# Keys by transposes of the staged keys, edge columns on GpSimd, the transposed mix copied by ScalarE, and new steps in the loop

**Profiler page.** The page is one execution under the profiler, slowest core; times in us unless marked ns, Lnnn a source line. Parts: engine busy times, 40 slices in busy tenths (PEclk is TensorE's granted clock), DMA queues, the critical chain, the costliest instruction groups (busy, mean ns, idle before and its releaser), DMA issues.

```text
span 488.9 us, 7030 instructions; the slowest of 8 cores (485.2 to 488.9 us)
## 1 busy us (share of the span) xinstructions
PE 406.6 (83%) x2413; PEld 201.2 (41%) x2413; DVE 223.8 (46%) x319; ACT 211.0 (43%) x396; POOL 82.6 (17%) x76
## 2 busy tenths in 40 slices
PE   0249388988768587678889999999998999999995
PEld 0246254433234243334444544444443444444442
DVE  0233176985286678936975433334441201222222
ACT  4643127754775989825864433333330110011111
POOL 0700052949114404040110001100000000000000
PEclk9978789999878857979999999999998999999999
DMA  7999999850579996039999902999902022222121
GB/s 205 239 173 176 200 164 179 212 88 1 86 117 166 264 168 107 0 66 193 283 183 192 202 5 42 146 170 165 167 1 87 1 86 87 86 87 82 49 85 43
DMA packets 14098, 61.77 MB, mean 126 GB/s; under 512 B 2384, under 2 KB 4976, under 8 KB 9456
## 3 DMA queue, kind: packets, MB, share of 16 engines
q0 software_dynamic: 5728, 35.88, 45.3%
q1 hardware_dynamic: 8336, 25.45, 16.5%
HBM read 87.75 MB, written 9.45 MB: 199 GB/s over the span
## 4 chain that ended last, share of the span: by engine, by line
PE 66%; DMA 11%; DVE 9%; issue 6%; ACT 5%; POOL 2%; DVEq 0%; SPq 0%; ACTq 0%; POOLq 0%
PE ps L574 23%; PE ps L559 23%; DMA XA<-w_kv_p 9%; PE ps L332 5%; PE ps L423 5%; PE ps L355 4%; DMA STG<-x_p 2%; DVE XB L821 1%; PE ps L435 1%; DVE XB L852 1%; DVE XB L850 1%; PE ps L386 1%; ACT STG L608 1%; ACT RF L585 1%; DVE STG L831 1%
## 5 line engine op out<-in xcount | busy, mean ns | idle before, releaser
L574 PE MATMUL ps<-XB,XA 128*128 128x512 bf16 x512 | 112.4, 383 | 2.0 <-DVE XA L971 2.0
L574 PEld LDWEIGHTS ps<-XB,XA 128*128 128x128 bf16 x512 | 50.4, 99 | 64.0 <-issue 4.7
L971 DVE TENSOR_TENSOR XA<-STG 128x512 bf16<-128x512 f32 x64 | 44.2, 692 | 64.5 <-ACT STG L730 64.5
L730 ACT ACTIVATE STG<-ps 128x512 f32<-128x512 f32 x64 | 38.0, 597 | 69.6 <-PE ps L559 68.8
L559 PE MATMUL ps<-RC,RD 128*128 128x512 bf16 x256 | 55.6, 379 | 0.0
L981 DVE SCALAR_TENSOR_TENSOR STG<-ps,stat,RF 128x1024 f32<-128x1024 f32 x7 | 9.0, 1284 | 85.3 <-ACT stat L754 85.3
L750 ACT ACTIVATE STG<-ps 128x1024 bf16<-128x1024 f32 x7 | 7.2, 1023 | 89.8 <-PE ps L574 89.8
L559 PEld LDWEIGHTS ps<-RC,RD 128*128 128x128 bf16 x256 | 25.0, 98 | 30.2
L423 PE MATMUL ps<-XA,RD 128*128 128x512 bf16 x128 | 30.8, 400 | 1.3 <-DVE RD L778 0.7
L332 PE MATMUL ps<-RC,XA 128*128 128x512 bf16 x128 | 31.5, 409 | 0.1
L559 PE MATMUL ps<-RC,XA 128*128 128x512 bf16 x128 | 28.1, 379 | 1.7 <-DVE RC L878 1.7
(11 more groups left out here) (207 smaller groups left out, 609.8 us busy)
## 6 DMA issues: line engine op xcount, KB each, us to landing
XB<-w_down_p POOLq DMA_DIRECT2D x8, 1024.0 KB, 22.7
XA<-mod_w_p POOLq DMA_DIRECT2D x5, 1024.0 KB, 13.4
XB<-mod_w_p POOLq DMA_DIRECT2D x4, 1024.0 KB, 13.4
RD<-w_up_p POOLq DMA_DIRECT2D x4, 1024.0 KB, 18.6
STG<-x_scratch SPq DMA_DIRECT2D x8, 512.0 KB, 4.0
y<-STG SPq DMA_DIRECT2D x7, 512.0 KB, 2.6
RD<-mod_w_p POOLq DMA_DIRECT2D x3, 1024.0 KB, 30.4
STG<-x_p SPq DMA_DIRECT2D x1, 2048.0 KB, 10.9
```

Of the source, the lines that this page charges most:

```text
L574: ins = pe.matmul(PS[t % 4][:, hf * 512:(hf + 1) * 512], lhsT=actT[:, c, t * 128:(t + 1) * 128], rhs=wdn[:, c, hf * 512:(hf + 1) * 512], s ...
L730: act.activation(out=RL[n % 4], in_=bank(n % 4 if n < 12 else n % 8), func=AF.Relu).then_inc(f_relu, 1)
L971: dve.tensor_tensor(out=actT[:, c, th * 512:th * 512 + 512], in0=rl, in1=rl, op=ALU.mult).then_inc(f_act, 1)
```

**Starting point.**

- median of 3 runs: 490.61 us (490.25 to 491.43)
- profiled execution, its own time: 490.43 us
- its span (slowest core, core 0): 488.9 us
- granted TensorE clock, mean over the span: 0.929
- PE / PEld busy: 406.6 (83%) / 201.2 (41%) us
- DVE / ACT / POOL busy: 223.8 (46%) / 211.0 (43%) / 82.6 (17%) us

**Task.**

```python
h = rmsnorm(x, g_pre_mix[l]) * (1.0 + scale1) + shift1
z = h @ w_in[l]
q, k, v, lx, lg = jnp.split(z, [...], axis=-1)
attn = latent_attention(rope_2d(q), rope_2d(k), v, ctx_k, ctx_v, attn_sink[l])   # prompts: context_attention(q, k, v, sink)
xc = centred_conv(lx, conv_w[l], conv_b[l])                  # 4 taps over time
a_f, u_f = rglru_coeffs(xc, ...)                             # a = exp(c r log_sigmoid(lam)), u = sqrt(1 - a^2) i xc
hs_f, hl_f = lru_scan(a_f, u_f, h0_f, reverse=False)         # h = a_t h + u_t; a_b, u_b: reversed
lru = (hs_f + hs_b).astype(x.dtype) * jax.nn.gelu(lg)
mix = jnp.concatenate([attn, lru], axis=-1) @ w_out[l]
x = x + gate1 * rmsnorm(mix, g_post_mix[l])
h2 = rmsnorm(x, g_pre_mlp[l]) * (1.0 + scale2) + shift2
f = jnp.square(jax.nn.relu(h2 @ mlp_w_up[l])) @ mlp_w_down[l]
x = x + gate2 * rmsnorm(f, g_post_mlp[l])
return x, k, v, jnp.stack([hl_f, hl_b], axis=1)
```

**Patch.** The transposed keys (rotations 0 and 1) are no longer projected: TensorE transposes the f32 keys staged by ScalarE, and this stands behind the eight projections of keys and values. The edge columns of the convolution's input, and the zeroing of the decay at sequence borders, go from VectorE to GpSimd. The copy of the transposed mix to SBUF goes from VectorE to ScalarE, two steps behind the transposes. The steps of rotations, modulation, recurrence chunks and output projections are new.

```diff
--- before.py
+++ after.py
@@ -40,11 +40,11 @@
 ROPE = [(0, 0), (1, 0)] + [(th, jj) for th in range(2) for jj in range(1, 5)]
 
 ROPE_BUF = [0, 1, 2, 0, 1, 2, 3, 2, 3, 2]
-RP_AT = {0: 6, 2: 7, 4: 8, 7: 9}
-RP_DVE = {t + 1: j for t, j in RP_AT.items()}
+RP_AT = {0: 6, 1: 7, 8: 8, 9: 9}
+RP_DVE = {t + 2: j for t, j in RP_AT.items()}
 NORM_OFF = 6
-MIXT_OFF = 13
-MIXC_OFF = 13
+MIXT_OFF = 12
+MIXC_OFF = 14
 
 MB_IDX = {4: 0, 5: 1, 10: 2, 11: 3}
 
@@ -70,17 +70,17 @@
 NSTEP = NU + MIXC_OFF + 1
 
 
-BASE = {1: 6, 2: 32, 3: 46}
-LRU_AT = {'lx0': -23, 'lx1': -23, 'edges': -23, 'conv0': -22, 'tap0': -15, 'tap1': -13, 'tap2': -11, 'xcb': -22, 'gate0': 2, 'gate1': 2, 'a0': 3, 'a1': 6, 'gate2': 3, 'a2': 4, 'gate3': 6, 'sqrt': 9, 'ux': 10, 'u': 11, 'scan0': 16, 'scan1': 17, 'sum': 9}
+BASE = {1: 7, 2: 33, 3: 47}
+LRU_AT = {'lx0': -23, 'lx1': -22, 'edges': -20, 'conv0': -21, 'tap0': -19, 'tap1': -13, 'tap2': -11, 'xcb': -16, 'gate0': 1, 'gate1': 2, 'a0': 3, 'a1': 9, 'gate2': 4, 'a2': 6, 'gate3': 9, 'sqrt': 12, 'ux': 10, 'u': 12, 'scan0': 16, 'scan1': 17, 'sum': 11, 'edge2': 7}
 STEPS = [[] for _ in range(NSTEP)]
 for _what, _off in LRU_AT.items():
     for _c in range(1 if _off >= 0 else 2, 4):
         STEPS[BASE[_c] + _off].append((_what, _c))
 
-MOD_AT = {5: 4, 12: 5, 15: 6, 23: 7, 41: 8, 43: 9, 53: 10, 66: 11}
+MOD_AT = {6: 4, 12: 5, 16: 6, 27: 7, 36: 8, 47: 9, 50: 10, 52: 11}
 MOD_DVE = {t + 1: n for t, n in MOD_AT.items()}
 
-PRE = [("lx", n) for n in range(4)] + [("rp", j) for j in range(2)] + [("kv", t) for t in range(8)] + [("gate", n) for n in range(8)] + [("rp", j) for j in range(2, 6)] + [("lg", m) for m in range(8)]
+PRE = [("lx", n) for n in range(4)] + [("kv", t) for t in range(8)] + [("rp", j) for j in range(2)] + [("gate", n) for n in range(8)] + [("rp", j) for j in range(2, 6)] + [("lg", m) for m in range(8)]
 
 GEN = []
 for _t in range(NSTEP):
@@ -349,11 +349,17 @@
 
             th, jj = ROPE[j]
             out = bank(BANK[("rp", j)])
-            wt, col, row = (wkv, 0, 0) if jj == 0 else (wq, (jj - 1) * 128, 256 + (jj - 1) * 128)
             pe_before(pe, ("rp", j))
+            if jj == 0:
+                pe.wait_ge(kv_cp, 4 * th + 4)
+                for t in range(4):
+                    ins = pe.transpose(out=out[:, t * 128:(t + 1) * 128], in_=KVS[4 * th + t][:, 0:128], identity=identf[:])
+                ins.then_inc(rp_mm, 1)
+                return
+            wt, col, row = wq, (jj - 1) * 128, 256 + (jj - 1) * 128
             for k in range(8):
                 pe.matmul(out, lhsT=wt[:, k, col:col + 128], rhs=hT[:, k, th * 512:(th + 1) * 512], start=k == 0, stop=False)
-            pe.wait_ge(bias_ok, 2 if jj == 0 else 3)
+            pe.wait_ge(bias_ok, 3)
             pe.matmul(out, lhsT=ROWB[:, row:row + 128], rhs=ONES, start=False, stop=True).then_inc(rp_mm, 1)
 
         def pe_lx(pe, c, th):
@@ -464,8 +470,7 @@
             pe.wait_ge(d_wkv, 16)
             pe_bias_row(pe, wkv, 6, 256)
             pe.wait_ge(ones_ok, 1)
-            for j in range(2):
-                pe_rp(pe, j)
+            pe.wait_ge(bias_ok, 2)
             for t in range(NTT):
                 pe_before(pe, ("kv", t))
                 for k in range(8):
@@ -474,6 +479,8 @@
             pe.wait_ge(d_wq, 16)
             pe.wait_ge(bias_ok, 1)
             pe_bias_row(pe, wq, 7, 512)
+            for j in range(2):
+                pe_rp(pe, j)
             pe.wait_ge(d_gatew, 16)
             for r in range(4):
                 pe_gates(pe, 0, r)
@@ -514,13 +521,13 @@
                         pe_gemc2(pe, MOD_AT[t], BANK[("mod", MOD_AT[t])])
                     else:
                         pe_gemv(pe, MOD_AT[t], BANK[("mod", MOD_AT[t])])
-                if t == 77:
+                if t == 80:
                     pe.wait_ge(d_wout, 16)
                     pe.wait_ge(p_ok, NU)
                     pe.wait_ge(mixl_ok, 4)
                     pe.wait_ge(mixc_ok, 2)
                     pe_out(pe, 0)
-                if t == 87:
+                if t == 86:
                     pe.wait_ge(mixa_ok, 15)
                     pe_out(pe, 1)
             pe.wait_ge(fs_ok, 8)
@@ -583,6 +590,10 @@
             if k >= NPT:
                 act.wait_ge(pv_ok, 4 * (UNITS[k - NPT][0] + 1))
             act.activation(out=PT[k % NPT], in_=bank(S_BANK[k % 4]), func=AF.Exp, scale=0.125, bias=vcol(V_CTXB) if ctx else 0.0).then_inc(p_ok, 1)
+
+        def act_mixc(act, i):
+            act.wait_ge(mixt_ok, i + 1)
+            act.activation(out=mixT[:, 0:4, i * 128:(i + 1) * 128], in_=bank(4).bitcast(BF16)[:, 0:512].rearrange("p (c n) -> p c n", c=4), func=AF.Copy).then_inc(mixc_ok, 1)
 
         def act_lxcp(act, c, th):
             act.wait_ge(lx_mm, 2 * c + th + 1)
@@ -690,7 +701,10 @@
             for t in range(NSTEP):
                 if t < NU:
                     act_exp(act, t)
-                if t == 78:
+                if t in MIXC_AT:
+                    act.wait_ge(gemv_ok, 2)
+                    act_mixc(act, MIXC_AT[t])
+                if t == 86:
                     act_sq(act, 0)
 
                 for what, c in STEPS[t - 1] if t >= 1 else []:
@@ -772,11 +786,6 @@
             dve.wait_ge(modadd, n - 3)
             dve.tensor_tensor(out=dst, in0=MBR[u % 2], in1=dst, op=ALU.mult).then_inc(mod_ok, 1)
 
-        def dve_mixc(dve, i):
-            dve.wait_ge(mixt_ok, i + 1)
-            dve.wait_ge(gemv_ok, 2)
-            dve.tensor_copy(out=mixT[:, 0:4, i * 128:(i + 1) * 128], in_=bank(4).bitcast(BF16)[:, 0:512].rearrange("p (c n) -> p c n", c=4)).then_inc(mixc_ok, 1)
-
         def dve_norm(dve, m):
             i, g = m // 2, m % 2
             o = bank(3 + g)[:, 0:260].rearrange("p (j n) -> p j n", j=4)
@@ -801,14 +810,6 @@
             m = ROPE_BUF[j]
             dve.stream_shuffle(out=RPS[m], in_=bank(b), mask=[(lane + 16) % 32 for lane in range(32)]).then_inc(rp_rd, 1)
             dve.tensor_tensor(out=RPC[m], in0=bank(b), in1=ropeC[:, th * 512:(th + 1) * 512], op=ALU.mult).then_inc(rp_rd, 1)
-
-        def dve_edges(dve, c):
-            lxb = LXB[c % 2]
-            dve.wait_ge(lx_cp, 2 * c + 2)
-            dve.memset(lxb[:, 0:1, 0:2], 0.0)
-            dve.memset(lxb[:, 3:4, 258:259], 0.0)
-            dve.tensor_scalar(out=lxb[:, 1:4, 0:2], in0=lxb[:, 0:3, 256:258], scalar1=fl, scalar2=None, op0=ALU.mult)
-            dve.tensor_scalar(out=lxb[:, 0:3, 258:259], in0=lxb[:, 1:4, 2:3], scalar1=fl, scalar2=None, op0=ALU.mult).then_inc(lx_edge, 1)
 
         def dve_conv(dve, c, n):
             j = (0, 1, 3)[n]
@@ -833,9 +834,6 @@
                 for dd in range(2):
                     dve.wait_ge(usx_ok, 2 * c + dd + 1)
                     dve.scalar_tensor_tensor(out=T3[dd], in0=T3[dd], scalar=1.0, in1=T1[dd], op0=ALU.add, op1=ALU.mult).then_inc(u_ok, 1)
-                a3 = [T2[dd].rearrange("p (s n) -> p s n", s=4) for dd in range(2)]
-                dve.tensor_scalar(out=a3[0][:, 1:4, 0:1], in0=a3[0][:, 1:4, 0:1], scalar1=fl, scalar2=None, op0=ALU.mult).then_inc(lx_edge2, 1)
-                dve.tensor_scalar(out=a3[1][:, 0:3, 255:256], in0=a3[1][:, 0:3, 255:256], scalar1=fl, scalar2=None, op0=ALU.mult).then_inc(lx_edge2, 1)
             if r in (7, 8):
                 dd = r - 7
                 vb = dd * 4 + c
@@ -910,16 +908,14 @@
             dve.tensor_scalar(out=ROWB[:, 0:256], in0=bank(6)[:, 0:256], scalar1=1.0 / 64, scalar2=None, op0=ALU.mult).then_inc(bias_ok, 1)
 
             dve.wait_ge(d_rope, 32)
-            dve_edges(dve, 0)
-            dve_rope(dve, 0)
             for n in range(3):
                 dve_conv(dve, 0, n)
-            dve_rope(dve, 1)
-            dve_edges(dve, 1)
             for n in range(3):
                 dve_conv(dve, 1, n)
             dve.wait_ge(b_mm, 3)
             dve.tensor_scalar(out=ROWB[:, 256:768], in0=bank(7), scalar1=1.0 / 64, scalar2=None, op0=ALU.mult).then_inc(bias_ok, 1)
+            dve_rope(dve, 0)
+            dve_rope(dve, 1)
             dve_rope(dve, 2)
             dve_rope(dve, 3)
             dve_lru(dve, 0, 4)
@@ -934,11 +930,9 @@
 
             dve.wait_ge(sinke_ok, 1)
             for t in range(NSTEP):
-                if t in MIXC_AT:
-                    dve_mixc(dve, MIXC_AT[t])
                 if t in NORM_AT:
                     dve_norm(dve, NORM_AT[t])
-                if t == 84:
+                if t == 87:
                     dve.wait_ge(modadd, 8)
                     dve.wait_ge(mod_ok, 6)
                     dve_x1(dve, 0)
@@ -949,8 +943,6 @@
                         dve.wait_ge(d_gb, 32)
                     dve_mod(dve, MOD_DVE[t], BANK[("mod", MOD_DVE[t])])
                 for what, c in STEPS[t]:
-                    if what == "edges":
-                        dve_edges(dve, c)
                     if what in ("tap0", "tap1", "tap2"):
                         dve_conv(dve, c, int(what[3]))
                     if what in ("a2", "ux", "u", "scan0", "scan1"):
@@ -1024,6 +1016,21 @@
```

(34 more changed lines are left out.)

**Outcome.** The edit hardly moved the run time (-0.42%).

The change made the kernel faster by 0.42%: the ratio of the changed kernel to the kernel before is 0.9958, with a 95% interval of 0.9946 to 0.9970 (medians 488.91 and 490.96 us, 21 runs each). Run again for the experiments, beside other runs of the kernel before, it gave 0.9946 (0.9924 to 0.9967). That is 2.1 us, where 4.0 were forecast. The time lies inside the stated range of 482.5 to 491 us; the gain is half of the forecast one.

What follows compares the result with a forecast made beforehand. TensorE was taken to bound the start and everything after the loop, with a chain across engines bounding the loop; 2 us from the start plus 2 us in the loop gave 486.6 us, range 482.5 to 491.

Steps and rivals of the forecast that it cites:

- The start: Stretch before the attention loop, TensorE's from 60 to 90 us: fewer projections and waits bring the loop net 2 us earlier.
- a wait of 1.57 us: Before the seventh of eight key and value projections, TensorE waits for VectorE's second rotation read; forecast to go.
- waits of 1.5 us: New TensorE waits before the loop: 0.5 us for the bias row, about 1 us at the fifth and sixth gate matmul.
- The transposes: Before the loop, eight f32 transposes of 0.27 us, 2.2 us, replace two key projections of 3.9 us together, leaving 1.7 us.
- the gates: Before the loop, the fifth and sixth gate matmul reuse the rotations' banks, read by VectorE after both convolutions: about 1 us lost.
- The wait for the bias row: Before the loop, TensorE now waits for the bias row: 0.5 us lost.
- The loop: Attention loop: VectorE loses eight copies and 9.1 us waiting, ScalarE gains 4.8 us; net gain 2 us to GpSimd's last sum.
- may add or take as much: In the loop, the steps' new places could add or take as much as the 2 us counted there.
- From there on TensorE bounds the kernel and the change touches little.: After GpSimd's last sum, on which the first output projection starts at once: TensorE bounds, little change; no size given.
- The strongest way to the other side: In the loop, ScalarE's 4.8 us and the later last chunk, some 1.4 us, outweigh the start: 493 us; chance of slower 0.15.

**Why the prediction had the direction right and the size wrong.**

The forecast was 4.0 us faster (486.6 us), the sum of 2 us from the stretch before the attention loop and 2 us in the loop. Measured were 2.1 us (ratio 0.9958, 0.9946 to 0.9970).

**The main cause of the gain: the transposed keys.** With them alone, and every step of the loop, edge and copy left as before, the kernel's ratio is 0.9888 (0.9874 to 0.9902), 5.5 us faster. **The main cause of what is missing: the new places of the steps, taken together.** The whole change with the steps of rotations, recurrence chunks, modulation products and loads put back (and the zeroing of the decay at borders back on VectorE) has 0.9863 (0.9846 to 0.9881), against 0.9958 and 0.9946 with the new places: they cost about 0.8%, 4 us, more than the whole measured gain. The kernels with old and with new places were timed beside different runs of the kernel before; the traces up to the MLP give 3.2 to 4.3 us for the same difference.

**The start: two key projections of 1.95 us go, eight transposes of 0.27 us come, a wait of 1.57 us goes and waits of 1.5 us come; net 2 us (1.8 by these terms).** The mechanism was right and two terms were mis-sized. The start gave 3.5 us (first exp at 102.6 us instead of 106.1, mean of the cores; 3.2 on core 0). The transposes were priced by the length of one, 0.27 us, times eight, 2.2 us. In the profile after they take 1.04 us together, as they overlap and follow each other at 0.11 us:

```profile
74.27 0.87 PE ps L356 x8
75.14 0.88 PE ps L380 x4
```

(the chain that ended last of the changed kernel: start us, us on the chain, what). The row that the 0.27 us was taken from gave the overlap away: 16 transposes of 272 ns each were busy for 3.0 us together, 0.19 us for one. The Trainium skill, TensorE: Matmul & The Clock Gate, Part 4: PE-mode transpose, gives about 275 ns for one bf16 transpose of 128x128 in a kernel. For one alone the trace agrees, with 272 ns for the f32 ones here. Eight times the page's figure would be 2.2 us, an estimate; the row of eight took 1.04.

The other term is the gates. About 1 us was set against the gain for the fifth and sixth gate matmul, which wait for VectorE's reads of the rotations. These waits came, 0.43 and 0.85 us, but waits for ScalarE of 1.13 and 0.20 us at the same gates went, and the stretch of the gates is 3.74 us long in both kernels. The wait for the bias row was near its size, 0.68 us where 0.5 was set. The wait of 1.57 us that went stood before the sixth of the eight projections, not the seventh; that changes nothing in the sum. With the transposes at 0.87 us, the gates at nothing and the bias row at 0.68 the terms give 3.9 us, somewhat above what was measured.

**The loop: VectorE loses eight copies and 9.1 us of waiting, ScalarE gains eight copies; net gain of 2 us up to the last sum.** This is the step that failed. Up to the last exp the loop took 109.5 us instead of 104.7, 4.8 us more, and the last sum came 0.4 us earlier instead of 4 (at 212.7 us, mean of the cores, instead of 213.1). By the traces the 4.8 us fall into three parts: 2.5 us less with the transposed keys alone (102.2 us); 2.1 us more when the copies, the edges and the transposes of the mix are moved too, on the old steps (104.3 us); 5.2 us more with the new places.

So the moves that relieve VectorE, from which the 2 us were to come, gave nothing in the loop on the old steps. The time that an engine no longer stands waiting was counted as time gained. At the new steps the move of the copies is worth much: with them back on VectorE there the ratio was 1.0073, over 1.1% worse, and in its trace a copy stands behind a wait of 8.9 us for GpSimd's edges. And the new places were entered as a zero that "may add or take as much". They took it, and more than that.

One part of that is shown: the fourth of the loop's modulation products moved from step 23 to 27, and GpSimd, which reloads its weight buffer at step 14, stood 13.8 us for it in its own order; the edges, just moved to GpSimd, came late, VectorE waited 7.5 us for them and TensorE 5.05 us for VectorE. Issuing that load and the next at step 28 took the ratio to 0.9900 (0.9887 to 0.9913). In the loop up to the last exp that was worth 1.9 us of the 5.2. The rest of the better ratio lies mostly behind the start of the down projection, where the mean core took 116.3 us instead of 117.4 as a stretch of 3.4 us at the lower clock was absent; what keeps it away is not shown.

The rest is not settled to one table. Most of the loop's loss against the kernel before lies in units 50 to 60 of the 76 (18.8 us instead of 14.3), with the last chunk. Neither the old modulation table alone (0.9975) nor the old chunk table alone (1.0457, with a load 25.5 us late, which hides what the chunks' steps cost by themselves) nor the last chunk's square roots two steps earlier (0.9947) gave it back. With the last two modulation products later (0.9959) these units took 16.5 us, and the next fifteen 17.3 instead of 13.0. Only all the old places together did. What these runs show is that the tables hold as a set; which pair of steps makes those ten units long stays open.

**The clock.** The windows table over those units, then over the rest up to the last exp (us, busy times and counts of TensorE, its weight loads, VectorE, ScalarE, GpSimd, then granted clock, DMA share, GB/s), for the kernel before and for the changed one, core 0:

```profile
184.60:199.10 14.50, 9.22 (x68) 4.31 (x66) 12.81 (x16) 13.44 (x21) 5.21 (x2) 0.79 0.42 76
199.10:210.80 11.70, 8.10 (x89) 4.37 (x89) 10.84 (x18) 8.61 (x17) 2.41 (x2) 1.00 0.00 0
```
```profile
181.20:200.00 18.80, 13.57 (x95) 5.92 (x93) 12.88 (x18) 16.53 (x25) 6.58 (x5) 0.77 0.32 58
200.00:213.00 13.00, 8.40 (x73) 4.47 (x74) 9.12 (x14) 9.30 (x18) 3.84 (x2) 0.50 0.01 1
```

The last 13 us of the changed loop ran wholly at 1.2 GHz, on all eight cores, where the kernel before had 2.4 on five of them and 0.87 to 0.88 of it on three. Against that, the first tile's output projection ran almost wholly at the full clock (3.75 us instead of 5.84). From the first exp to the MLP 53.3 us were at the lower level instead of 45.2. That the clock by itself costs the 4 us has one run against it: with the square roots two steps earlier only 45.7 us were at the lower level, and the ratio was the same as with 52.9.

**"From there on TensorE bounds the kernel and the change touches little."** This missed a term: from the last exp to the MLP the changed kernel takes 40.3 us instead of 43.5. The gain remains with all other places put back (40.2), and is absent with the transposed keys alone (43.9), so it comes with what is left of the change: the later output projections, the new steps of the transposes and copies of the mix, the copies on ScalarE or the edges on GpSimd. No run parts the first two; with the copies alone back on VectorE it is 41.8 us.

**The strongest way to the other side: ScalarE sets the pace of the loop, its copies push the last sum back by more than the start gained, 493 us.** Counted from the first exp the last sum was pushed back, by 3.1 us, nearly what the start gained. But with the copies on ScalarE and the old places it came 1.5 us sooner than in the kernel before, so it was the places and not the copies. And the last sum did not set the end any more: on core 0 it ends at 213.6 us, and the output projection starts 2.2 us later.

The sum that was measured: 3.5 us from the start, 3.2 us behind the last exp, less 4.8 us in the loop, is 1.9 us. The direction was right by the start, and by a stretch that was held to change little; in the loop the forecast had the sign wrong. That the total came near half of the forecast is two gains under-counted and a loss left out.

**What to carry to other kernels.**

When engines share one table of steps, a blocked instruction holds what stands behind it on its engine, and a load placed for a buffer's sake can hold up arithmetic two engines away. Look in the waits for an engine that stands at one step for work placed at a much later one (here GpSimd, 13.8 us at step 14 for a product at step 27). Do not count an engine's removed wait as time gained unless the chain runs through it, and do not enter a new placing as zero. Price a row of short instructions by the busy time of its group over their number, not by the length of one. When a change bundles a cheaper computation with a new placing, time the computation in the old places first: here it alone was worth 5.5 us, and the bundle 2.1.

**What the runs showed that was not expected.**

- Eight f32 transposes of 128x128 in a row took 1.04 us from first start to last end, at 0.11 us each, though one lasts 0.27 us.
- The kernel with the transposed keys alone shortened the loop as well, by 2.5 us up to the last exp: in the stretch of 110 to 130 us TensorE's granted clock on core 0 was 1.00 instead of 0.91, with no step of the loop changed and the start 2.9 us shorter. The one core of the kernel before without the low stretch took the same 15.8 us for units 10 to 20 as all cores did here.
- A stretch of 3.4 us at 0.5 of the clock as the down projection began, near 370 us, cost a core about 1.7 us (118.0 us to the end instead of 116.3). Three cores had it in the kernel before, five in the changed one, none in the one with two loads later, though the MLP is the same in all.
- One table of steps put back alone cost 25.5 us of waiting for a load (ratio 1.0457), while the same table put back with its fellows belongs to the fastest kernel of the study (0.9863).
